# Two transformer blocks on one core: the RMS norms of the second block without their ten products of zeros

## The edit

The function that issues products of a column of zeros with 512 columns of zeros is removed, and `rms()` ends with the spread of the inverse roots. The products wrote to bank 1 of the accumulator `aux`, which nothing reads before it is written anew. The four products of zeros at the start of `ffn()` (L592) stay.

```diff
-            def keep_busy(count):
-                for _ in range(count):
-                    pe.matmul(aux[:, 1, :].rearrange("p (n t) -> p n t", n=8), zero_w[:, 0:1].to_broadcast([P, P]),
-                              zero_w[:, :].unsqueeze(1).to_broadcast([P, 8, 64]), start=True, stop=True, skip_group_check=True)
-
             def rms():
                 token_sums(MG, 0)
                 spread_inverse(0)
-                keep_busy(10)
```

## What the kernel has to compute

```python
def rmsnorm(x, g):
    xf = x.astype(jnp.float32)
    y = xf * lax.rsqrt(jnp.mean(xf * xf, axis=-1, keepdims=True) + EPS)
    return (y * g.astype(jnp.float32)).astype(x.dtype)

def modulate(h, shift, scale):
    return h * (1.0 + scale) + shift

# in second_block, per layer
h_lat = modulate(rmsnorm(x, norm1_g[l]), sh1, sc1)
z_lat = h_lat @ w_in[l]
...
x = x + g1 * out_lat
h2 = modulate(rmsnorm(x, norm2_g[l]), sh2, sc2)
x = x + g2 * conv_ffn(h2, ...)
```

## The kernel as it stood

| what | value |
|---|---|
| median of three runs | 3021.04 us |
| profiled execution, its own time | 3019.51 us |
| its span | 3017.7 us |
| TensorE busy | 2919.8 us, 97% of the span |
| GpSimd, ScalarE, VectorE busy | 72%, 50%, 36% |
| mean granted TensorE clock | 0.973 |

### One profiled run, no edit

How to read it: one execution, slowest core, us unless ns; L and a number is a source line. 1 busy time by engine, 2 the same in 40 slices (tenths; PEclk the granted TensorE clock), 3 DMA queues, 4 the chain that set the end, 5 groups by cost and what they waited for, 6 DMA issues and landing times.

```text
span 3017.7 us, 51871 instructions
## 1 busy us (share of the span) xinstructions
PE 2919.8 (97%) x21822; PEld 2692.0 (89%) x21822; DVE 1097.9 (36%) x1976; ACT 1515.8 (50%) x1999; POOL 2179.8 (72%) x912
## 2 busy tenths in 40 slices
PE   7998989999999999999999999999999999999999
PEld 7886969989877969989899999888899999889999
DVE  2411422122313331331552444326534342564433
ACT  4666454445665464454564444445654444465443
POOL 6667788886767688887667786665586866557677
PEclk9999999999999989999999999999999999999999
DMA  6445455555445455554445454533354554434454
GB/s 220 138 153 171 156 179 181 184 189 175 147 154 182 159 191 168 182 197 154 149 149 171 154 186 157 190 129 129 128 174 148 181 182 156 133 126 157 151 182 154
DMA packets 136521, 495.39 MB, mean 164 GB/s; under 512 B 15072, under 2 KB 17760, under 8 KB 135136
## 3 DMA queue, kind: packets, MB, share of 16 engines
q1 hardware_dynamic: 131904, 480.53, 47.6%
q10 hardware_dynamic: 4384, 11.54, 1.1%
HBM read 488.86 MB, written 3.15 MB: 163 GB/s over the span
## 4 chain that ended last, share of the span: by engine, by line
PE 83%; ACT 5%; DVE 4%; POOL 2%; DVEq 2%; issue 1%; ACTq 1%; DMA 1%; SPq 0%
PE lin L473 18%; PE lin L474 17%; PE lin L475 17%; PE aux L473 4%; PE aux L475 4%; PE aux L474 4%; POOL wlo L452 2%; PE lin L499 2%; PE aux L566 2%; PE lin L501 2%; PE lin L500 2%; ACT whi L1030 2%; PE aux L641 1%; PE aux L917 1%; PE lin L616 1%
## 5 line engine op out<-in xcount | busy, mean ns | idle before, releaser
L452 POOL TENSOR_TENSOR wlo<-raw,whi 128x1024 fp32r<-128x1024 f32 x908 | 2179.6, 2416 | 828.6 <-ACT whi L1030 827.4
L1030 ACT ACTIVATE whi<-raw 128x1024 fp32r<-128x1024 f32 x908 | 949.3, 1057 | 975.8 <-PE lin L475 713.8
L473 PE MATMUL lin<-in_hi,whi 128*128 128x256 f32 x3968 | 1146.5, 289 | 25.1 <-POOL wlo L452 22.3
L474 PE MATMUL lin<-in_lo,whi 128*128 128x256 f32 x3968 | 1128.0, 284 | 0.0
L475 PE MATMUL lin<-in_hi,wlo 128*128 128x256 f32 x3968 | 1127.6, 284 | 0.0
L473 PEld LDWEIGHTS lin<-in_hi,whi 128*128 128x128 f32 x3968 | 767.2, 193 | 60.8 <-issue 46.6
L474 PEld LDWEIGHTS lin<-in_lo,whi 128*128 128x128 f32 x3968 | 767.5, 193 | 0.8
L475 PEld LDWEIGHTS lin<-in_hi,wlo 128*128 128x128 f32 x3968 | 766.4, 193 | 0.0
L473 PE MATMUL aux<-br_hi,whi 128*128 128x256 f32 x880 | 249.1, 283 | 0.0
L474 PE MATMUL aux<-br_lo,whi 128*128 128x256 f32 x880 | 249.0, 283 | 0.0
L475 PE MATMUL aux<-br_hi,wlo 128*128 128x256 f32 x880 | 249.0, 283 | 0.0
(11 more groups left out here) (247 smaller groups left out, 3688.4 us busy)
## 6 DMA issues: line engine op xcount, KB each, us to landing
raw<-in_wstream SPq DMA_DIRECT2D x908, 512.0 KB, 3.3
Z<-in_rel ACTq DMA_DIRECT2D x2, 1536.0 KB, 7.0
Z<-in_mem_t ACTq DMA_DIRECT2D x2, 1024.0 KB, 7.0
kv_store<-Z ACTq DMA_DIRECT2D x2, 1024.0 KB, 6.8
Z<-kv_store ACTq DMA_DIRECT2D x2, 1024.0 KB, 12.7
x<-in_x_t SPq DMA_DIRECT2D x1, 1024.0 KB, 4.9
Z<-in_ctx_t SPq DMA_DIRECT2D x1, 1024.0 KB, 4.9
out_x<-x SPq DMA_DIRECT2D x1, 1024.0 KB, 3.9
```

The costliest lines, as they stand in the source:

```text
L452: pool.tensor_tensor(wlo[s][:, :], raw[s][:, :], whi[s][:, :].bitcast(F32), ALU.subtract).then_inc(lo_pool, 1)
L473: pe.matmul(out, wh, xh, start=start, stop=False, skip_group_check=True)
L474: pe.matmul(out, wh, xl, start=False, stop=False, skip_group_check=True)
L1030: act.activation(whi[s][:, :], raw[s][:, :], ACT.Copy).then_inc(hi_ready, 1)
```

## Forecast, written ahead of the run

The prediction took TensorE as the bound of the chunk behind each norm: five sites losing 2 us each at half clock, 10 us, less 1.7 us given back, +8 us, so 3029 us, range 3021 to 3036 us.

## On the chip

The edit hardly moved the run time (+0.31%).

Twenty runs of each kernel on the same chips gave a median of 3026.36 us for the kernel without the zeros (3018.96 to 3039.40) and 3019.22 us for the kernel before (3009.64 to 3025.08). The ratio worked out from all the runs is 1.0031, with a 95% interval of 1.0021 to 1.0041: 9.4 us slower, between 6 and 12 us. (It isn't the quotient of the two medians, which lie 7.1 us apart; the two means lie 9.6 us apart, and both differences are inside the interval.) The profiled execution has a span of 3024.3 us.

A forecast was written before the change was run, and what follows sets the result against it.

The forecast's parts named there:

- The zeros keep TensorE busy; without them it is idle and meets the real products at half speed.: At each norm's gap: zeros bring the clock from 0.50 to full in 1.5 to 4.4 us; without them, 3.5 us idle.
- The zeros filled a gap and, at three of the five norms, held nothing up.: Between inverse-root spread and first real product: TensorE awaits normed x's first quarter; removal gains nothing at norms one, three, five.
- At the second and the fourth norm they were late by 0.86 and 0.87 us, 1.7 us in all.: At norms two and four: zeros end after the first quarter is ready; removing them gives back about 1.7 us.
- Real products at 0.50 for about 4 us at each norm.: Behind each norm without zeros: 4 us at half clock, taken between the zeros' 1.5 to 4.4 us and 5.4 us elsewhere.
- Each microsecond at 0.50 costs half a microsecond.: In the real products behind each norm: 4 us at half clock do 2 us less work, 10 us over five sites.
- The sum.: Over all five norms: 10 us lost to half clock, less 1.7 us given back, +8 us.
- The other side: the clock comes back with time since its fall.: Rival at each gap: clock full again when real products begin, only 1.7 us come off, 3019.3 us; no separate chance given.
- Nothing takes it back, since the quarters come faster than TensorE uses them.: In the chunk behind each norm: VectorE's quarters come 2.5 us apart, TensorE is the bound, so the loss stays.

## Looking back

### Why the prediction was nearly right, and where its terms were off

**What costs the time.** The kernel without the zeros is 9.4 us slower (ratio 1.0031, 1.0021 to 1.0041), because TensorE's granted clock is still at 0.50 when the products behind each of the five norms begin, and stays there for 5.4, 5.9, 3.3, 3.9 and 6.0 us of them. With the zeros it was full again before them at three of the norms and within 0.6 us at the other two. At half clock the products of 256 columns come 0.213 us apart, at full clock 0.120 us. The five chunks (the 96 products behind each norm) took 57.56 us before and 67.51 us after, 9.95 us more. That the zeros helped by what they are, and not by keeping the engine from idling, was shown by filling the same gap with eight float32 products of one column: TensorE was busy for 3.37 of 3.40 us there, the chunks began at the same moment behind the spread of the inverse roots, and still the kernel was 0.29% slower (0.16% to 0.42%), with chunks of 12.6 to 13.6 us. (These products differ from the zeros in columns, type and values at once; the number of columns and the type were not tried apart.) With the zeros taken from two of the five norms only, those two chunks grew by 1.96 and 1.44 us, and the kernel was slower by 0.13% (0.02% to 0.25%). With five products of zeros in place of ten it was also 0.13% slower (0.01% to 0.26%), and the one chunk that found the clock restored took 11.35 us in spite of 1.4 us of idle time ahead of it.

**The zeros keep TensorE busy; without them it is idle and meets the real products at half speed.** Right in what happens: it was idle for 3.5 us at each norm, and the real products began at 0.50. But keeping the engine busy is not all that the zeros do, as the one-column products show: the engine was just as busy with them and met the real products at 0.50 too. I had read the clock as full 1.5 to 4.4 us after the zeros began; it was 2.0 to 4.6 us (at the fifth norm it was full at 2819.5 and not at 2819.0, as the stretch from 2819.00 to 2820.00 has a mean of 0.74).

**The zeros filled a gap and, at three of the five norms, held nothing up.** Right. TensorE waits there for the first quarter of the normed x, and from the spread to the first real product it took 4.73 or 4.74 us at the first, third and fifth norm, with and without them.

**At the second and the fourth norm they were late by 0.86 and 0.87 us, 1.7 us in all.** Wrong in size. I read the end of the zeros as 1863.70 and 2478.18 us, by the length of their records. But the real products did not wait for the end of these records. At the second norm the first one began at 1863.15 us:

```profile
1863.15 0.78 PE L473 MATMUL lin<-in_hi,whi 128*128 128x256 f32 x1
```

That is 0.31 us behind the quarter (1862.84), and the same at the fourth norm, where it is 0.11 us at a norm that the zeros did not delay. So they were late by 0.2 us, and without them the two norms won 0.21 us each, 0.42 us in all.

**Real products at 0.50 for about 4 us at each norm.** Somewhat short: it was 24.5 us over the five norms, 4.9 us each, from 3.3 to 6.0. Before, two norms already had 0.6 us each.

**Each microsecond at 0.50 costs half a microsecond.** Slightly too much. The products of 256 columns came 0.213 us apart at half clock and 0.120 us apart at full clock, so a microsecond at half clock does the work of 0.56 us and loses 0.44. The Trainium skill, page "TensorE: Matmul & The Clock Gate", section "Wait — 56ns, not 53.3ns?", states a start-to-start of N ÷ 1.2 GHz when cold. For 256 columns that makes an estimate of 213 ns, and the trace agrees. For the full clock it has N ÷ 2.4 GHz plus about 2.5 ns, an estimate of 109 ns, where these rows show 120 ns, and the measurement decides.

**The sum.** Forecast 10 less 1.7 = 8 us; measured in the trace 9.95 less 0.42 = 9.5 us, and 9.4 us in the runs. The forecast time of 3029 us stands beside a median of 3026.36 us, inside the range of 3021 to 3036. That the 10 us of the chunks came out as 9.95 us is luck in part: the time at half clock was too small (4 us against 4.9), the loss in each microsecond of it too large (0.5 against 0.44), and the two cancelled. The 1.7 us taken off were too large and made the sum 1.3 us too small. The chance was a little higher for "within 0.3%" (0.53) than for slower (0.43), and the ratio of 1.0031 lies at that border, just beyond it, with an interval that covers both sides.

**The other side: the clock comes back with time since its fall.** It did not. At the first norm it fell in both kernels as the spread of the inverse roots began. With the zeros it was full 1.4 us ahead of the first real product (1659.0 against 1660.36), and without them 5.4 us behind it (1663.8 against 1658.42). The same page of the Trainium skill, "TensorE: Matmul & The Clock Gate", section "What's actually happening", says that "the default state is throttled, and activity releases the throttle". The runs agree for the wide products; the one-column products, 3.4 us at each norm, did not release it here.

**Nothing takes it back, since the quarters come faster than TensorE uses them.** Right for the chunks and the layers behind them. The low parts of the quarters come 2.5 us apart, and TensorE takes 2.9 us for the 24 products of a quarter even at full clock. The profiled execution without zeros was 1.93 us ahead of the one before where the first norm's spread began, 0.44 us behind at the end of its chunk (1671.55 against 1671.11), and still 0.45 us behind at 1851.48 against 1851.03, shortly before the next norm. Over the whole second half 1 us of the 9.5 us did come back between the norms in these two executions.

### What to carry to other kernels

A gap of a few microseconds on TensorE can be worth filling with wide products of nothing, if the clock is low when it begins: here ten products of 512 columns of zeros, 3.3 to 4.5 us at each of five norms, saved 0.3%. Size the filler by the gap, and read the gap's end from the start of the next product and not from the end of the filler's records. Half as many left 0.13% on the table, and twice as many cost 0.22% by starting the real work late, so "more is safer" doesn't hold. Judge a filler by the granted clock of the stretch behind it and by the distance between the real products there, and not by the busy share of the gap: eight float32 products of one column made TensorE just as busy, and the kernel was as slow as with none (0.29% against 0.31%).

### What the runs showed that I had not expected

- Sixteen float32 products of one column appear as 32 records and took 6.83 us at half clock, 0.21 us for each record. That is as long as a product of 256 columns takes at that clock (0.213 us). I had read 0.2 us as the price of a whole product and made the filler twice too long.
- With the clock low ahead of the norm and no filler, up to 6.0 us of dense products ran at 0.50 before the full clock was granted. It differed from norm to norm (3.3 to 6.0 us in one execution), so one norm doesn't give the price of another, nor one profile the price of the change: the time of the kernel without filler spread over 20 us (3018.96 to 3039.40).
- A filler that is almost long enough can miss. With five products of zeros, one norm of five got the full clock before its chunk (11.35 us) and four did not (12.86 to 13.45 us), in the one execution that was profiled.
